# Mixer of a fused eight-core kernel: the second gate pair and the gate queries are multiplied ahead of the keys, the levels of the recurrence sit between the halves of the wide units, five elementwise products move to GpSimd, and the fine levels work on 96 columns

**Trace summary.** One profiled execution on the slowest core, in us unless ns is written; L12 is line 12 of the kernel. 1 busy time (PEld: TensorE's weight loads), 2 busy tenths in 40 slices (PEclk: granted clock), 3 DMA queues, 4 the chain that ended last, 5 costly groups with the idle time before them and its releaser, 6 DMA issues.

```text
span 904.6 us, 12709 instructions; the slowest of 8 cores (895.6 to 904.6 us)
## 1 busy us (share of the span) xinstructions
PE 866.3 (96%) x5370; PEld 737.0 (81%) x5370; DVE 550.7 (61%) x611; ACT 452.1 (50%) x491; POOL 46.1 (5%) x34
## 2 busy tenths in 40 slices
PE   7999999999999999999999788999999999899995
PEld 7999999999999999998778575666666666666663
DVE  4654444444433343245799986787768788578784
ACT  6434222222223122237959456766667666476662
POOL 0000000000000010010023212000020000200000
PEclk9999999999999999999999799888888888788898
DMA  8332222222222322338335429999999999969800
GB/s 256 124 99 90 94 93 93 94 93 94 65 65 96 96 68 95 103 117 251 126 123 169 145 75 321 342 345 342 334 343 343 345 338 333 345 230 322 290 1 13
DMA packets 26283, 165.40 MB, mean 183 GB/s; under 512 B 3693, under 2 KB 4589, under 8 KB 8948
## 3 DMA queue, kind: packets, MB, share of 16 engines
q1 hardware_dynamic: 25652, 163.55, 53.7%
q10 hardware_dynamic: 576, 1.05, 0.5%
HBM read 163.20 MB, written 1.39 MB: 182 GB/s over the span
## 4 chain that ended last, share of the span: by engine, by line
PE 86%; DVE 8%; ACT 3%; DMA 1%; issue 1%; SPq 0%; DVEq 0%; ACTq 0%
PE ps L1244 43%; PE ps L1263 26%; PE ps L1524 12%; DVE w_low L353 1%; DMA resid<-in_x 1%; DVE mixer L930 1%; DVE smalls L929 1%; PE ps L1552 1%; PE ps L1600 1%; DVE mixer L994 1%; ACT w_high L459 1%; PE ps L1461 1%; PE ps L1307 0%; PE ps L1500 0%; PE ps L1439 0%
## 5 line engine op out<-in xcount | busy, mean ns | idle before, releaser
L353 DVE TENSOR_TENSOR w_low<-raw,w_high 128x2048 fp32r<-128x2048 f32 (+3 forms) x72 | 152.0, 2116 | 78.7 <-ACT w_high L459 43.5
L459 ACT ACTIVATE w_high<-raw_more 128x2048 fp32r<-128x2048 f32 x78 | 149.7, 1920 | 78.3 <-PE ps L1263 30.5
L459 ACT ACTIVATE w_high<-raw 128x2048 fp32r<-128x2048 f32 (+3 forms) x76 | 133.4, 1758 | 107.3 <-PE ps L1244 59.6
L353 DVE TENSOR_TENSOR w_low<-raw_more,w_high 128x2048 fp32r<-128x2048 f32 x76 | 173.7, 2287 | 19.2 <-ACT w_high L459 18.1
L1244 PE MATMUL ps<-x_high,w_high 128*128 128x264 f32 x736 | 149.7, 285 | 0.2 <-ACT mixer L573 0.2
L1244 PE MATMUL ps<-x_low,w_high 128*128 128x264 f32 x736 | 149.4, 284 | 0.0
L1263 PE MATMUL ps<-w_high,tok_high 128*90 128x512 f32 x264 | 116.0, 440 | 0.7 <-DVE tok_low L1120 0.7
L1263 PE MATMUL ps<-w_high,tok_low 128*90 128x512 f32 x264 | 114.5, 434 | 0.0
L1244 PEld LDWEIGHTS ps<-x_low,w_high 128*128 128x128 f32 x736 | 114.4, 189 | 0.0
L1244 PEld LDWEIGHTS ps<-x_high,w_high 128*128 128x128 f32 x736 | 113.2, 188 | 0.4 <-ACT mixer L573 0.3
L1244 PE MATMUL ps<-x_high,w_low 128*128 128x264 f32 x768 | 97.7, 285 | 0.0
(11 more groups left out here) (263 smaller groups left out, 1100.9 us busy)
## 6 DMA issues: line engine op xcount, KB each, us to landing
raw_more<-in_w_up SPq DMA_DIRECT2D x52, 1024.0 KB, 18.1
raw<-in_w_up SPq DMA_DIRECT2D x35, 1024.0 KB, 5.2
raw_more<-in_w_dn SPq DMA_DIRECT2D x26, 1024.0 KB, 17.7
raw<-in_w_dn SPq DMA_DIRECT2D x16, 704.0 KB, 4.3
raw<-in_w_dn SPq DMA_DIRECT2D x7, 1024.0 KB, 17.6
raw<-in_w_out SPq DMA_DIRECT2D x4, 1024.0 KB, 5.4
tail<-in_pool_in SPq DMA_DIRECT2D x1, 2816.5 KB, 26.0
resid<-in_x SPq DMA_DIRECT2D x4, 528.0 KB, 11.4
```

Source lines behind the costliest of these rows:

```text
L353: ops.tensor_tensor(w_low[:, n % 2, 0:w], raw(n), w_high[:, n % 2, 0:w], ALU.subtract) \
L459: a.activation(w_high[:, n % 2, 0:unit_width(n)], raw(n), ACT.Copy).then_inc(high_done, 1)
```

**Old kernel.**

- median of 3 runs: 904.42 us (904.03 to 905.57)
- the profiled execution: 906.73 us, its span 904.6 us on core 3
- spans, cores 0 to 7: 904.0, 901.3, 903.8, 904.6, 898.5, 897.8, 895.6, 895.9 us
- granted TensorE clock, cores 0 to 7: 0.927, 0.927, 0.926, 0.924, 0.936, 0.934, 0.943, 0.943
- TensorE busy: 866.3 us (96%)
- VectorE busy: 550.7 us (61%)
- ScalarE busy: 452.1 us (50%)
- GpSimd busy: 46.1 us (5%)
- chain that ended last: PE 86%, DVE 8%, ACT 3%, DMA 1%, issue 1%

**Task.**

```python
z = u @ w_in
aq, af, ai, ag, bq, bk, bv, bqi, bki, bw = jnp.split(z, split_at, axis=-1)
# part a: a gated recurrence
qa = silu(aq); ka = (1 - lb) * sigmoid(-af); va = ai
log_f = logaddexp(log(lb), log1p(-lb) + log_sigmoid(af))
oa, s_fin = hgrn2_recurrence(qa, ka, va, log_f, s0)
oa = rms_norm(oa) * o_gain * sigmoid(ag)
# part b: attention over the keys that an indexer picks
score = sum_h relu(qi_h . ki) * wi_h ;  top_k(score + admissible, 128)
ob = softmax(q . k on the picked keys) @ v
out = concat([oa, ob]) @ w_out
```

**Modification.**

- Order of the units: AF, QI, BQ, AF2, AQ, KH, AG, AI, OUT; new PSUM banks for it.
- The gates of pair 2 (`gates_abs`, `small_exp`, `small_ln`, `key_exp`, `gates_sig`, `gates_sum`) follow at once on those of pair 1, ahead of the keys.
- `pairs(i)` is put between the highs and lows of AG and AI and around the scores, no longer after AI. Levels 2 to 7 compute columns 32 to 127 alone; levels 3 to 6 also build on 96.
- Levels 0 and 1 are copied into `att` by ScalarE; only 6 `collect` are left on VectorE.
- GpSimd now makes the two `decayed_keys` products, the product of `ag_tok` with the gain, and the lows of AI+1 and OUT; VectorE makes the lows of AG and AI that GpSimd made before.
- The first score is added to `adm` at once, so one addition goes.
- The 16 rounds are cut 2, 1, 1, 1, 1, 1, 9; the 9 are followed by the masks and probabilities with nothing between.

```diff
-U_QI, U_BQ, U_KH, U_AQ, U_AF2, U_AG, U_AI, U_OUT = (U_AF + n for n in (1, 3, 5, 7, 9, 10, 12, 14))
+U_QI, U_BQ, U_AF2, U_AQ, U_KH, U_AG, U_AI, U_OUT = (U_AF + n for n in (1, 3, 5, 6, 8, 10, 12, 14))
+FINE = 32
-ROUNDS = 2, 3, 5
+ROUNDS = 2, 1, 1, 1, 1, 1
-    return n in (U_AG, U_AI, U_AI + 1) or n in U_FFN
+    return n in (U_AI + 1, U_OUT) or n in U_FFN
 # SyncE
-            for name, count in (("level_done", len(LEVELS) + 1), ("og_done", 1)):
+            for name, count in (("level_done", len(LEVELS) - 1), ("og_done", 1)):
 # ScalarE
+            key_abs(0)
+            high_part(U_AQ + 1)
+            gates_abs(1)
+            high_part(U_KH)
+            key_exp(0)
+            small_exp(1)
+            small_ln(0, "gate_l2")
+            small_ln(1, "gate_l")
+            act.wait_ge(s["q_summed"], 1)
+            act.wait_ge(unit_used, U_AQ + 2)
+            a.activation(qa_tok[0:WIN], ps[0:WIN, AQ_BANK, :], ACT.Silu, scale=win_rn[0:WIN]).then_inc(s["qa_evac"], 1)
+            key_abs(1)
+            key_exp(1)
+            small_ln(1, "gate_l2")
             high_part(U_KH + 1)
...
+            def level_copied(i):
+                act.wait_ge(s["level_mm"], i + 1)
+                out = by(ps[:, PAIR_BANKS[i], :], HEADS)
+                h = LEVELS[i]
+                for at in range(0, P, 2 * h):
+                    last = a.activation(att[at:at + h, :, at + h:at + 2 * h], out[at:at + h, :, at + h:at + 2 * h], ACT.Copy)
+                last.then_inc(s["level_copied"], 1)
...
+            level_copied(0)
+            level_exp(2)
+            level_copied(1)
+            level_exp(3)
+            keys_t("ki_t_mm", KI_T_BANK, ki_t, "ki_t_evac")
 # VectorE
+            z_out(1)
             dve.wait_ge(s["bq_evac"], 1)
...
             gates_sum(0)
+            gates_sig(1)
+            low_part(dve, v, U_KH + 1)
...
+            gates_sum(1)
+            low_part(dve, v, U_AG)
+            level(0)
+            v.tensor_tensor(q_decayed, q_exp, qa_t[:, :, WIN_IN_TILE:P], ALU.mult).then_inc(s["qs_done"], 1)
+            level(1)
...
+            low_part(dve, v, U_AI)
+            top_rounds(ROUNDS[0])
+            level(3)
+            collect(2)
...
+            top_rounds(ROUNDS[1])
+            level(4)
+            collect(3)
             top_rounds(ROUNDS[2])
+            level(5)
+            collect(4)
+            top_rounds(ROUNDS[3])
+            level(6)
+            collect(5)
+            top_rounds(ROUNDS[4])
+            collect(6)
+            top_rounds(ROUNDS[5])
+            collect(7)
+            top_rounds(TOP_ROUNDS - sum(ROUNDS))
...
+            for h in range(HEADS):
+                masked(h)
+            for h in range(HEADS):
+                probabilities(h)
 # GpSimd
-            low_part(pool, g, U_AG)
-            low_part(pool, g, U_AI)
-            pool.wait_ge(s["gate_ls"], 2)
-            low_part(pool, g, U_AI + 1)
-            for i in range(len(LEVELS)):
+            for i in range(4):
                 level_diff(i)
+            pool.wait_ge(s["k_done"], 1)
+            level_diff(4)
+            low_part(pool, g, U_AI + 1)
+            level_diff(5)
+            decayed_keys(0)
+            level_diff(6)
+            decayed_keys(1)
+            pool.wait_ge(s["ag_evac"], 1)
+            g.tensor_tensor(ag_tok[0:WIN], ag_tok[0:WIN], in_b["o_gain"][0:WIN], ALU.mult).then_inc(s["og_done"], 1)
+            low_part(pool, g, U_OUT)
 # TensorE
+            column_unit(U_AF2, Z_BANKS[1], x_parts)
+            row_units(U_AQ, [(AQ_BANK, WIN)], [window])
+            row_units(U_KH, [(KH_BANKS[t], ROWS[t]) for t in range(TILES)], tiles, between=(None, turned_in_keys))
+            row_units(U_AG, [(AG_BANK, WIN)], [window], between=(lambda: pairs(0), indexer_keys_turned))
+            pairs(1)
             pe.wait_ge(s["ki_t_evac"], 1)
             for h in range(IDX_HEADS):
                 scores(h)
+            pairs(2)
+            row_units(U_AI, [(AI_BANKS[t], ROWS[t]) for t in range(TILES)], tiles,
+                      between=(lambda: pairs(3), lambda: (pairs(4), pairs(5))), tile_done=s["ai_tile"])
+            pairs(6)
+            pairs(7)
...
+            for t in range(TILES):
+                kd_turned(t)
             logits(0)
             logits(1)
-            for t in range(TILES):
-                kd_turned(t)
             logits(2)
-            pairs(2)
             logits(3)
```

More of the change, by code:

```diff
@@ L72 @@
 U_AF = U_DN1 + 2 * DC
-U_QI, U_BQ, U_KH, U_AQ, U_AF2, U_AG, U_AI, U_OUT = (U_AF + n for n in (1, 3, 5, 7, 9, 10, 12, 14))
[L74 to L83, removed]
+U_QI, U_BQ, U_AF2, U_AQ, U_KH, U_AG, U_AI, U_OUT = (U_AF + n for n in (1, 3, 5, 6, 8, 10, 12, 14))
+Z_BANKS = (0, 4), (0, 4)
+QI_BANK, BQ_BANK, AQ_BANK, AG_BANK = 2, 3, 7, 4
+KH_BANKS = 2, 3, 6, 0, 1
+KI_T_BANK, QI_T_BANK, K_T_BANK, QA_T_BANK = 0, 4, 2, 5
+Q_T_AT = 3, P
+SCORE_BANKS = 0, 2
+AI_BANKS = 0, 1, 2, 3, 5
+PAIR_BANKS = 7, 6
+FINE = 32
+KD_BANKS = 5, 4
+S400_BANK, STILE_BANK, O_BANK, PV_BANK, OA_BANK = 5, 4, 6, 3, 7
 P_BANKS = 0, 1, 2
 OUT_BANK = 0
-ROUNDS = 2, 3, 5
+ROUNDS = 2, 1, 1, 1, 1, 1
 X_BANKS = 4, 5, 2, 3
@@ L365, in source @@
             def source(n):
-                for first, name in ((U_FFN[0], None), (U_OUT, "w_out"), (U_AI, "w_ai"), (U_AG, "w_ag"), (U_AF2, "w_af2"),
-                                    (U_AQ, "w_aq"), (U_KH, "w_kh"), (U_BQ, "w_bq"), (U_QI, "w_qi"), (U_AF, "w_af"),
+                for first, name in ((U_FFN[0], None), (U_OUT, "w_out"), (U_AI, "w_ai"), (U_AG, "w_ag"), (U_KH, "w_kh"),
+                                    (U_AQ, "w_aq"), (U_AF2, "w_af2"), (U_BQ, "w_bq"), (U_QI, "w_qi"), (U_AF, "w_af"),
                                     (U_DN1, "w_dn1"), (0, "w_up1")):
@@ L391, in _ @@
             sync.dma_start(mix_a, d["mix_a"]).then_inc(mix_a_in, 16)
-            for n in range(U_BQ, U_KH + 1):
+            for n in range(U_BQ, U_AQ + 1):
                 load(n)
@@ L395, in _ @@
             sync.dma_start(given_state, d["state"]).then_inc(state_in, 16)
-            for n in range(U_KH + 1, U_FFN[0] - 1):
+            for n in range(U_AQ + 1, U_FFN[0] - 1):
                 load(n)
@@ L588, in _ @@
             a.activation(resid_tok[0:WIN], wide(6, WIN, D_MODEL), ACT.Copy).then_inc(s["rtok_done"], 1)
-            high_part(U_KH)
+            high_part(U_AF2)
             gates_abs(0)
+            high_part(U_AQ)
             small_exp(0)
@@ L662, in _ @@
             a.activation(e_mid, e_mid, ACT.Exp).then_inc(s["emid_done"], 1)
+            act.wait_ge(unit_used, U_KH + 2)
+            act.wait_ge(s["mixer_zeroed"], 1)
+            for t in range(TILES):
+                r = ROWS[t]
+                a.activation(k_tok[0:r, t], ps[0:r, KH_BANKS[t], 0:V_IN_KH], ACT.Copy, scale=x_rn[0:r, t:t + 1]) \
+                    .then_inc(s["k_evac"], 1)
+            high_part(U_AG + 1)
+            for t in range(TILES):
+                r = ROWS[t]
+                a.activation(va[0:r, t, 0:AI0], ps[0:r, KH_BANKS[t], V_IN_KH + DH:KH], ACT.Copy, scale=v_rn[0:r, t:t + 1]) \
+                    .then_inc(s["kh_evac"], 1)
+            level_copied(0)
[3 more added lines that the diff above has]
+            keys_t("ki_t_mm", KI_T_BANK, ki_t, "ki_t_evac")
+            high_part(U_AI)
+            for h in range(IDX_HEADS):
+                relu(h)
+            act.wait_ge(s["k_summed"], 1)
+            a.activation(k_root, k_sum, ACT.Sqrt, bias=eps[:, 0:1], scale=1.0 / DH).then_inc(s["k_rooted"], 1)
+            high_part(U_AI + 1)
+            act.wait_ge(unit_used, U_AG + 2)
+            a.activation(ag_tok[0:WIN], ps[0:WIN, AG_BANK, :], ACT.Sigmoid, scale=win_rn[0:WIN]).then_inc(s["ag_evac"], 1)
+            level_exp(4)
+            decayed_keys(0)
+            level_exp(5)
             decayed_keys(1)
+            level_exp(6)
+            high_part(U_OUT)
             for t in range(TILES):
@@ L668, in _ @@
                     .then_inc(s["ai_evac"], 1)
-            for i in (2, 3):
-                level_exp(i)
+            act.wait_ge(s["q_t_mm"], 1)
+            keys_t("k_t_mm", K_T_BANK, k_t, "k_t_evac")
+            a.activation(q_t, by(ps[:, Q_T_AT[0], Q_T_AT[1]:Q_T_AT[1] + HEADS * WIN], HEADS), ACT.Copy) \
+                .then_inc(s["q_t_evac"], 1)
             def probability(h):
@@ L935, in _ @@
             low_part(dve, v, U_BQ + 1)
-            low_part(dve, v, U_KH)
+            low_part(dve, v, U_AF2)
+            low_part(dve, v, U_AQ)
             gates_sig(0)
@@ L943, in _ @@
             v.tensor_reduce(q_sum[0:WIN], q_square[0:WIN], AXIS_X, ALU.add).then_inc(s["q_summed"], 1)
+            low_part(dve, v, U_AQ + 1)
+            low_part(dve, v, U_KH)
             link(v.tensor_tensor(q_tok[0:WIN], q_tok[0:WIN],
@@ L977, in add_score @@
                 dve.wait_ge(s["relu_done"], h + 1)
[L978 to L982, removed]
+                v.scalar_tensor_tensor(sc, relu_sc[0:WIN, h % 2], wi[0:WIN, h:h + 1], sc if h else adm, ALU.mult, ALU.add) \
```

(105 more changed lines are left out.)

150 lines of the change are left out of this document (39 added, 111 removed).

**Estimate beforehand.** VectorE was taken to bound the stage: scores 484 us instead of 461, then 39 to 40 us of rounds and some 8 of masks and probabilities, turning at 531.5 instead of 534.97, about 3.5 us less: 901 us, between 893 and 907.

**Effect.** The kernel now needs 3.1% more time.

| | before | changed |
|---|---|---|
| median, slowest core | 904.97 us | 933.52 us |
| ratio, 95% interval | | 1.0313 (1.0293 to 1.0334) |
| the profiled execution, its span | 906.73 us, 904.6 us | 932.68 us, 930.6 us (core 4) |
| spans, cores 0 to 7 | in the table above | 920.1, 924.4, 922.1, 925.7, 930.6, 924.9, 926.2, 928.7 us |
| TensorE / VectorE / ScalarE busy | 866.3 / 550.7 / 452.1 us | 869.1 / 549.0 / 450.5 us |

A second measurement of both kernels, in a later sitting, gave 929.30 us against 902.85, 1.0307 (1.0280 to 1.0333).

What follows compares the result with a forecast made beforehand.

Steps and rivals of the forecast that it cites:

- What bounds the stage: Mixer, 510 to 520 us: VectorE sets the pace, busy 9.48 of 10 us, its chain running from scores to last top-k round.
- How much later the scores come: Ahead of the top-k rounds: gate pair 2, AG units, two levels and a wait move the scores' end from 461 to near 484 us.
- The first term: Gate pair 2's unit ahead of the keys: 96 products of 264 columns, an estimated 12 us later scores.
- The AG units and the levels ahead of the scores: Ahead of the scores: the AG units and two levels add an estimated 7 us.
- The wait for the second key unit's high part: Ahead of the scores: busy ScalarE makes TensorE wait for the high part of KH+1, by some 4 us.
- the slow case: Gate pair 2 delays KH+1 by 11 us rather than 4: near 908 us; slower by over 0.2% had chance 0.22.
- The stretch from the scores to the last round: VectorE behind the scores: less work, 39 to 40 us instead of 52, so the rounds end near 523.5 us.
- The key normalisation: VectorE behind the scores: five small products, 5.79 us while GpSimd made a low part, should drop to about 2.
- Masks and probabilities without levels between: Behind the last round: four of each at 0.93 us or less, some 8 us instead of 21.5, turning near 531.5 us.
- What follows is unchanged: From the turning of the probabilities on: no change in length, leaving the sum about 3.5 us less.

**Why the prediction of a small gain was wrong.**

The forecast was 901 us; the kernel took 933.5. The main cause of the slowdown is the new order of the units: gate pair 2's unit and the gate queries' two units, multiplied ahead of the keys, put off the indexer's scores, and the scores open the chain through the 16 top-k rounds. With these units alone moved in the kernel before, nothing added, it took 919.39 us against 902.85 for the unmoved one, 16.5 of the 26.5 us that the full change cost in that sitting (929.30 us). The rest lies in three smaller things that the change brought with it: the place of the second key unit's parts, GpSimd's low parts beside the levels, and TensorE's low clock behind its last long wait.

Lengths are medians of the eight cores. The mixer, from the sums of its norm to the first product of the output projection, took 137.6 us before and 164.4 us changed.

- **What bounds the stage.** Said: VectorE, from the end of the scores through the rounds. The mechanism was right: on core 3 the scores ended at 501.9 us where they had ended at 458.3 (the forecast had read 461), the last `max` at 550.4 for 512.6, and the first product of the output projection came at 575.6 for 543.5.
- **How much later the scores come: the step that failed.** Said: 23 us, as 12 for gate pair 2's unit, 7 for the AG units and two levels, 4 for a wait. Measured: 40.2 us (90.6 for 50.4). The first term was well sized: pair 2's unit alone moved ahead, 13.3 us. The gate queries were left out of the sum, since they had stood ahead of the scores already; but there they had filled TensorE's wait for the indexer's keys. Moved ahead of the keys too, they put the scores another 7.3 us later, and TensorE waited 5.5 us in their old place. Putting the second key unit's parts first gave back 6.1 us of the scores' delay. The AG units and the levels ahead of the scores are the other 13.5 us, not 7: with the levels behind the scores these came 6.0 us earlier, and 7.5 us are left for AG and whatever else differs.
- **The wait for the second key unit's high part.** Said: some 4 us, with 11 us as the way to a slower kernel. Measured: 11.3 us in one piece, as ScalarE and VectorE work off pair 2's gates first, in turns. With this unit's parts put ahead of the gates' steps the mixer took 158.4 us for 164.4, and the kernel 1.0239 times before. Even the price named for the slow case, 908 us, was far too small, as it held only this wait.
- **The stretch from the scores to the last round.** Said: 39 to 40 us instead of 52. Measured: 48.5 us instead of 54.3. The key normalisation did fall, five products from 5.79 us to 1.41. But GpSimd's lows, which had slowed it, now stood beside the levels: two products of 0.36 us took 3.33 and 3.79 us on core 4, and VectorE stood still for 2.7 us ahead of the copy of a level. Together these are some 9 us, about what the forecast was short by. It had read the effect of GpSimd in one place and did not ask where the moved low parts would meet VectorE next. With both lows on VectorE the stretch took 45.8 us, as the copies of the levels then waited longer (on core 3 5.0 us for 2.4), and the mixer 162.2 us for 164.4.
- **Masks and probabilities without levels between.** Said: 8 us instead of 21.5. Measured: 11.1 us instead of 24.2, counted from the end of the last `max`; this step held, and its gain of 13 us is the one that the forecast had named.
- **What follows is unchanged.** It was not: from the first turned probability to the output projection took 13.9 us for 8.7. TensorE waited 1.7 us of it for ScalarE, which had a high part ahead of its turn, and the 12 products with the values took 6.21 us on core 4 for 3.86 on core 3 before, in a stretch with a granted clock of 0.66 where the kernel before had 1.00. A granted clock of 0.50, as from 480 to 490 us with the three units moved in the kernel before, is the lower of the two levels, 1.2 GHz of 2.4. The Trainium skill, "TensorE: Matmul & The Clock Gate", section "What's actually happening", says that the array's clock is gated by how busy it has been of late; by that rule the traces agree. TensorE's idle time while VectorE ran the last rounds is not what slowed these 12 products: with 48 unread products in that wait the clock stayed at 1.00 to 560 us, and the 12 took 6.28 us all the same, again behind a wait of 1.7 us for ScalarE. That this short wait brings the clock down is argued, not shown. What the unread products did win was 2.5 us of the mixer, in the logits: real, but not the main cause.
- **The parts themselves.** The fine levels on 96 columns, one addition less, and the decayed keys and the gain on GpSimd, put alone into the kernel before, gave 905.06 us against 907.42: harmless.

With the second key unit's parts first, both lows on VectorE and the wait ahead of the last logits filled, the changed kernel took 921.60 us, 2.2 us above the kernel before with the three units moved, and its mixer 154.1 us for 154.6. So the account closes: of the 26.8 us that the mixer grew, 17.0 stand with the order of the three units and the rest with the three repaired things, whose gains alone, 6.0, 2.2 and 2.5 us, add up to what they gave together, 10.3. The 154 us are not the same inside: with the repairs the scores still end 14.0 us later than with the three units moved alone (85.0 us for 71.0), and what follows the probabilities takes 5.1 us more, but the rounds are 5.6 us shorter (45.9 for 51.5) and the masks and probabilities 13.7 us shorter (9.1 for 22.8). So the new places of the gates, AG and the levels gain about what they cost. Putting the levels behind the scores gave nothing: the scores came 6.0 us earlier and the rounds took 6.8 us longer.

Not tried was the changed kernel with its units in the old order, as its levels between the halves of AG and AI need pair 2's gates early. Not tried either was another order of the loads: ScalarE waited 1.5 to 3.8 us for the weights of the gate queries to land, and nothing shows what that cost. Open, too, is how much the later networks gave back: from the first product of the projection to the end core 3 took 350.1 us for 361.1, core 4 356.8 for 351.0.

**What to carry to other kernels.**

Before moving a block of independent matrix products, look at what it stands between: on the chain it costs its length in the new place, and the wait that it filled in the old place opens again, which costs as well if that wait lies on the chain. An in-order engine that alternates with another (here ScalarE and VectorE over the gates) delays whatever stands behind the exchange by the whole exchange, so weights that TensorE needs next belong ahead of it. A long product handed to GpSimd is not free when a product of VectorE that reads two tensors starts at that time: look for both in the same microseconds of the trace. And when runs come from different sittings, compare the length of the stage that was changed rather than whole times.

**What the runs showed of the hardware.**

- A low part on GpSimd (3.79 or 4.58 us) stopped a two-input product of VectorE until it ended: 3.33, 3.79 and once 5.96 us (there behind a 1.40 us product of GpSimd and a low part of 4.55) for work of about 0.36 us, while `max` and `match_replace`, which read one tensor of scores, kept their 0.75 to 0.77 us beside a low part of 3.79 (from 499 to 503 us with the three units moved in the kernel before). The Trainium skill, "GPSIMD Engine Reference", section "Specifications", says that GpSimd shares its SBUF interfaces with VectorE and contends with VectorE's instructions of two SBUF inputs; by that rule these rows agree.
- The granted clock does not follow the busy share of its own stretch: in the changed kernel it was 0.51 from 460 to 470 us with TensorE busy for 4.01 us, behind a stretch with 4.71, yet 0.74 from 540 to 550 with none at all, and 0.66 from 560 to 570 with 8.28. Where the loss shows is behind a wait, on work that is on the chain.
- Unread products in a wait kept the granted clock up (1.00 instead of 0.81 to 0.51 from 540 to 560 on core 3), but it fell to 0.66 in the next 10 us all the same, behind a wait of 1.7 us.
